# Six input slots at the start, a split copy of the sample's v, state columns written by ScalarE, and reordered calls in a fused encoder layer

**Profile.** The page is one execution under the profiler, slowest core; times in us unless marked ns, Lnnn a source line. Parts: engine busy times, 40 slices in busy tenths (PEclk is TensorE's granted clock), DMA queues, the critical chain, the costliest instruction groups (busy, mean ns, idle before and its releaser), DMA issues.

```text
span 884.9 us, 15823 instructions; the slowest of 8 cores (877.9 to 884.9 us)
## 1 busy us (share of the span) xinstructions
PE 783.9 (89%) x4875; PEld 453.1 (51%) x4918; DVE 573.7 (65%) x1007; ACT 509.5 (58%) x945; POOL 244.1 (28%) x303
## 2 busy tenths in 40 slices
PE   1487898997887397899999999999999999999995
PEld 1243443443444254466666544467777777754442
DVE  3297999899886188688888611157887887841111
ACT  2278899688866288677676511146666666641111
POOL 2020313013011232345555400024444444421000
PEclk9999999999998889899999999999999999999998
DMA  8696062262442666678887383334434434203333
GB/s 183 163 202 106 26 166 53 59 177 49 107 87 39 126 146 118 142 126 141 131 134 127 90 176 48 48 49 73 65 56 73 64 57 73 49 9 49 57 59 52
DMA packets 31891, 83.07 MB, mean 94 GB/s; under 512 B 11968, under 2 KB 12864, under 8 KB 30912
## 3 DMA queue, kind: packets, MB, share of 16 engines
q0 software_dynamic: 15216, 56.14, 39.4%
q1 hardware_dynamic: 16592, 25.91, 9.3%
HBM read 99.73 MB, written 20.62 MB: 136 GB/s over the span
## 4 chain that ended last, share of the span: by engine, by line
PE 67%; DVE 8%; issue 8%; ACT 7%; DMA 6%; POOL 1%; SPq 0%; DVEq 0%; ACTq 0%; POOLq 0%
PE ps L996 35%; PE ps L1030 20%; DMA sb_xio<-x 4%; PE ps L649 4%; PE ps L729 3%; PE ps L1000 3%; DVE sb_arena L1544 1%; DMA sb_cst<-cst 1%; DVE sb_xio L1723 1%; PE ps L991 1%; ACT sb_hn2T L1172 1%; PE ps L660 1%; POOL sb_arena L440 1%; DVE sb_arena L1715 1%; DVE sb_arena L1617 1%
## 5 line engine op out<-in xcount | busy, mean ns | idle before, releaser
L996 PE MATMUL ps<-sb_hn2T,sb_xio 128*128 128x343 bf16 (+1 forms) x2304 | 354.7, 311 | 8.3 <-DVE sb_arena L2009 6.1
L2009 DVE SCALAR_TENSOR_TENSOR sb_arena<-ps,sb_cst,sb_arena 128x341 f32<-128x341 f32 (+2 forms) x576 | 305.4, 590 | 61.4 <-ACT sb_arena L1470 61.0
L996 PEld LDWEIGHTS ps<-sb_hn2T,sb_xio 128*128 128x128 bf16 x2304 | 222.6, 99 | 119.9 <-issue 11.8
L1470 ACT ACTIVATE sb_arena<-ps,sb_cst 128x341 f32<-128x341 f32 (+2 forms) x288 | 186.4, 654 | 115.4 <-PE ps L1000 44.2
L500 POOL TENSOR_TENSOR sb_arena<-sb_arena 128x342 bf16<-128x342 f32 x144 | 131.0, 911 | 226.3 <-ACT sb_arena L1451 177.2
L1030 PE MATMUL ps<-sb_r,sb_arena 128*128 128x512 bf16 x799 | 175.2, 379 | 0.9
L1030 PEld LDWEIGHTS ps<-sb_r,sb_arena 128*128 128x128 bf16 x816 | 79.8, 98 | 95.9
L2035 DVE SCALAR_TENSOR_TENSOR sb_bc<-ps,sb_smf,sb_bc 128x1024 f32<-128x1024 f32 x17 | 21.8, 1284 | 155.4 <-ACT sb_smf L1497 155.4
L649 PE MATMUL ps<-sb_arena,sb_r 128*128 128x512 bf16 (+1 forms) x471 | 97.8, 364 | 7.5 <-ACT sb_arena L1077 3.3
L1492 ACT ACTIVATE sb_xio<-ps 128x1024 bf16<-128x1024 f32 x17 | 17.4, 1023 | 142.8 <-PE ps L1030 142.8
L1451 ACT ACTIVATE sb_arena<-sb_arena 128x342 f32<-128x342 f32 x144 | 70.8, 496 | 4.0 <-DVE sb_arena L2009 3.8
(11 more groups left out here) (122 smaller groups left out, 649.9 us busy)
## 6 DMA issues: line engine op xcount, KB each, us to landing
sb_xio<-w_up POOLq DMA_DIRECT2D x48, 512.0 KB, 6.1
sb_xio<-x SPq DMA_DIRECT2D x17, 512.0 KB, 6.8
sb_xio<-x POOLq DMA_DIRECT2D x17, 512.0 KB, 6.3
y<-sb_xio SPq DMA_DIRECT2D x17, 512.0 KB, 3.7
y<-sb_bc POOLq DMA_DIRECT2D x17, 512.0 KB, 5.4
sb_r<-w_down POOLq DMA_DIRECT2D x12, 512.0 KB, 7.2
sb_r<-w_in POOLq DMA_DIRECT2D x4, 1024.0 KB, 13.0
h<-sb_hn2T SPq DMA_DIRECT2D x9, 256.0 KB, 3.3
```

Source lines behind the costliest of these rows:

```text
L996: m = pe.matmul(bk[:, 0:n + 2], lhsT=wup[j % 3][:, kt, hb * 128:(hb + 1) * 128], rhs=hn2T[:, kt, t0:t0 + n + 2], start=(kt == 0), stop=(kt ...
L1470: act.activation(out=acc[:, 0:nq], in_=B[BANK[u] + i][:, 0:nq], func=AF.Identity, scale=C("wcf", 1, cc * 3), bias=C("bcf", 1, cc)).then_in ...
L2009: dve.scalar_tensor_tensor(out=acc[:, 0:nq], in0=bk[:, tap:tap + nq], scalar=C("wcf", 1, cc * 3 + tap), in1=acc[:, 0:nq], op0=ALU.mult, op ...
```

**Old kernel.**

- time, median of 3 runs: 888.02 us (887.24 to 888.71)
- profiled execution, time / span of its slowest core: 885.99 us / 884.9 us
- spans of the 8 cores: 877.9 to 884.9 us
- busy: TensorE / VectorE / ScalarE / GpSimd: 89% / 65% / 58% / 28% of the span
- chain that ended last: PE 67%, DVE 8%, issue 8%, ACT 7%, DMA 6%, POOL 1%

**Task.**

```python
def layer(x, h0, conv_prev, ffn_prev, reset_first, ...):
    hn = rmsnorm(x, g_pre1)
    z = hn @ w_in                                    # gate_a | xa | u | v
    xa_c, new_conv = causal_dwconv(xa, conv_prev, w_conv_a, b_conv_a)
    h, h_last = rg_lru(xa_c, h0, w_r, b_r, w_i, b_i, lam, reset_first)
    ya = rmsnorm(h * gelu(gate_a), g_out_a)
    vn = layernorm(v, g_v, b_v)                      # also an output, for the sample
    yb = rmsnorm(spatial_gate(u, vn, w_s, b_s), g_out_b)
    x = x + rmsnorm(concatenate([ya, yb]) @ w_o, g_post1)
    hn2 = rmsnorm(x, g_pre2)
    up = hn2 @ w_up
    upc, new_ffn = causal_dwconv(up, ffn_prev, w_conv_f, b_conv_f)   # width 3
    f = (gelu(upc[..., :D_FF]) * upc[..., D_FF:]) @ w_down
    return x + rmsnorm(f, g_post2), h_last, new_conv, new_ffn, vn
```

**Modification.** The first six input tiles get a slot of their own: the three slots of the mixer's result are used for tiles 3 to 5 until the result needs them. `pool_vs` is split in two, so that other calls can stand between the copy of v and the products for the output. The state columns are copied into the bank by ScalarE after the piece's product, and the identity product, the identity's buffer and its load are gone. All orders of calls in the mixer are new.

```diff
-    xi = [xio[:, n, :] for n in range(NXI)]
+    xi = [xio[:, n, :] for n in range(NXI + NXO)]
+    def x_slot(t):
+        return t if t < NXI + NXO else t % NXI
+    def x_landed(t):
+        return 16 * (1 if t < NXI + NXO else t // NXI)
     def sp_load(t):
-        if t >= NXI:
-            sp.wait_ge(v_xn, NORM[(1, t - NXI)] + 1)
-        sp.dma_start(out=xi[t % NXI], in_=x_d[ROW[t], :, :]).then_inc(m_x[t % NXI], 16)
+        if t >= NXI + NXO:
+            sp.wait_ge(v_xn, NORM[(1, t - NXI - NXO if t < 2 * NXI + NXO else t - NXI)] + 1)
+        sp.dma_start(out=xi[x_slot(t)], in_=x_d[ROW[t], :, :]).then_inc(m_x[x_slot(t)], 16)
     def sp_a():
         sp_load(0)
-        sp_gpre()
         sp_load(1)
         sp_load(2)
+        sp_gpre()
         sp_load(3)
         sp_load(4)
         sp_cst()
...
         sp_store(7)
+        sp_gvb()
         sp_store(8)
...
-        sp_store(11)
-        sp_gvb()
-        sp_h2(12)
...
-        sp.wait_ge(p_wo, 17)
-        sp.wait_ge(p_ss, 10)
-        sp.wait_ge(p_tr, 34)
-        sp.wait_ge(v_ys, 40)
-        sp.dma_start(out=ident[:, :], in_=ident_d[:, :]).then_inc(m_id, 16)
...
         pool.tensor_copy(out=vnb[0][:, :], in_=vf).then_inc(l_vb, 1)
+
+    def pool_vs2():
         pool.wait_ge(m_gv, 32)
         pool.tensor_tensor(out=vo, in0=vf, in1=gvb[:, :], op=ALU.mult).then_inc(l_vs, 1)
...
     def pool_a():
-        pool_ws()
         pool_ident()
         pool_win(1)
+        pool_ws()
+        pool_win(0)
+        pool_tp(0, 0)
+        pool_wri()
+        pool_win(2)
         pool_win(3)
-        pool_wri()
-        pool_tp(0, 0)
-        pool_win(0)
...
         pool_tp(4, 0)
+        pool_wup_first(0)
+        pool_wup_first(1)
         pool_tp(4, 1)
         pool_tp(4, 2)
+        pool_acc(2, 2)
+        pool_vs()
         pool_tp(4, 3)
-        pool_wup_first(0)
-        pool_vs()
-        pool_wup_first(1)
+        pool_acc(2, 3)
+        pool_vs2()
         pool_acc(3, 0)
         pool_acc(3, 1)
         pool_unit(0, 0, 0)
...
     def pe_a():
-        pe_c1()
-        pe_c2()
         pe_norm(1, 0)
         pe_norm(1, 1)
         pe_norm(1, 2)
         pe_norm(1, 3)
+        pe_norm(1, 4)
         pe_xa(0, 0)
         pe_xa(0, 1)
+        pe_c1()
         pe_xa(0, 2)
+        pe_c2()
         pe_xa(0, 3)
+        pe_v(0, 0)
...
     def pe_unit(h, j, p):
...
-        if withS:
-            o = _off["ffnst"]
-            for bk, cc in ((bg, j), (bl, 24 + j)):
-                pe.matmul(bk[:, n + 2:n + 134].rearrange("p (a b) -> p a b", a=2)[:, :, 0:2], lhsT=ident[:, :],
-                          rhs=cst[:, o + cc * 4:o + cc * 4 + 4].rearrange("p (a b) -> p a b", a=2), start=True,
-                          stop=True)
...
     def act_post(k, s):
...
+        else:
+            act.wait_ge(v_xn, NORM[(1, NXI + t)] + 1)
...
     def act_t0(h, j, p):
...
             act.wait_ge(p_up, 2 * u + i + 1)
+            if h == 1 and p == 2:
+                o = _off["ffnst"] + cc * 4
+                n = PIECES[p][1]
+                act.activation(out=B[BANK[u] + i][:, n + 2:n + 134].rearrange("p (a b) -> p a b", a=2)[:, :, 0:2],
+                               in_=cst[:, o:o + 4].rearrange("p (a b) -> p a b", a=2), func=AF.Copy).then_inc(a_st, 1)
+                act.wait_ge(a_st, 2 * j + i + 1)
```

More of the change, by code:

```diff
@@ L215, in S @@
         return sem(name)
-    m_cst, m_bc, m_gpre, m_gv, m_id, m_idb, m_ws, m_wri, m_vns, m_osm, m_gp2, m_h2, m_h2l, m_y = [S("m_" + n) for n in (
-        "cst", "bc", "gpre", "gv", "id", "idb", "ws", "wri", "vns", "osm", "gp2", "h2", "h2l", "y")]
-    m_x = [S("m_x%d" % n) for n in range(NXI)]
+    m_cst, m_bc, m_gpre, m_gv, m_idb, m_ws, m_wri, m_vns, m_osm, m_gp2, m_h2, m_h2l, m_y = [S("m_" + n) for n in (
+        "cst", "bc", "gpre", "gv", "idb", "ws", "wri", "vns", "osm", "gp2", "h2", "h2l", "y")]
+    m_x = [S("m_x%d" % n) for n in range(NXI + NXO)]
     m_ac = [S("m_ac%d" % n) for n in range(NXO)]
@@ L757, in pe_a @@
         pe_norm(1, 3)
+        pe_norm(1, 4)
         pe_xa(0, 0)
         pe_xa(0, 1)
+        pe_c1()
         pe_xa(0, 2)
+        pe_c2()
         pe_xa(0, 3)
-        pe_norm(1, 4)
+        pe_v(0, 0)
+        pe_v(0, 1)
+        pe_v(0, 2)
+        pe_v(0, 3)
+        pe_ri(0, 0)
+        pe_norm(1, 5)
+        pe_norm(1, 6)
+        pe_s(0, 0)
+        pe_s(0, 1)
+        pe_ri(0, 1)
+        pe_u(0, 0)
+        pe_s(0, 2)
+        pe_u(0, 1)
+        pe_u(0, 2)
         pe_g(0, 0)
@@ L816, in pe_a @@
         pe_u(1, 2)
+        pe_wo(0, 2)
+        pe_norm(1, 9)
+        pe_g(1, 1)
+        pe_g(1, 2)
+        pe_g(1, 3)
+        pe_norm(1, 10)
+        pe_ri(1, 2)
+        pe_ri(1, 3)
+        pe_norm(1, 11)
         pe_u(1, 3)
-        pe_norm(1, 11)
-        pe_v(2, 0)
-        pe_v(2, 1)
         pe_norm(2, 0)
@@ L823, in pe_a @@
         pe_xa(2, 1)
+        pe_norm(2, 1)
+        pe_v(2, 0)
+        pe_v(2, 1)
+        pe_v(2, 2)
         pe_ss(1, 1)
+        pe_v(2, 3)
         pe_wo(0, 3)
-        pe_ss(1, 0)
         pe_xa(2, 2)
         pe_xa(2, 3)
+        pe_ss(1, 0)
         pe_ri(2, 0)
-        pe_norm(2, 1)
         pe_norm(2, 2)
+        pe_g(2, 0)
+        pe_g(2, 1)
         pe_ri(2, 1)
-        pe_v(2, 2)
-        pe_v(2, 3)
         pe_wo(1, 0)
         pe_s(2, 0)
-        pe_g(2, 0)
-        pe_g(2, 1)
+        pe_s(2, 1)
+        pe_s(2, 2)
+        pe_u(2, 0)
+        pe_u(2, 1)
+        pe_u(2, 2)
+        pe_norm(1, 12)
+        pe_wo(1, 1)
+        pe_s(2, 3)
         pe_g(2, 2)
         pe_g(2, 3)
+        pe_ri(2, 2)
+        pe_u(2, 3)
+        pe_ri(2, 3)
         pe_norm(2, 3)
[L842 to L850, removed]
+        pe_wo(1, 2)
         pe_norm(1, 13)
-        pe_wo(1, 2)
         pe_norm(1, 14)
-        pe_u(2, 2)
+        pe_ss(2, 1)
+        pe_v(3, 0)
+        pe_v(3, 1)
         pe_norm(1, 15)
-        pe_u(2, 3)
+        pe_wo(1, 3)
+        pe_v(3, 2)
+        pe_norm(2, 4)
+        pe_v(3, 3)
         pe_xa(3, 0)
+        pe_ss(2, 0)
         pe_xa(3, 1)
         pe_xa(3, 2)
-        pe_ss(2, 1)
-        pe_wo(1, 3)
         pe_xa(3, 3)
-        pe_ss(2, 0)
-        pe_norm(2, 4)
+        pe_wo(2, 0)
         pe_g(3, 0)
-        pe_g(3, 1)
-        pe_g(3, 2)
-        pe_g(3, 3)
+        pe_norm(2, 5)
         pe_ri(3, 0)
-        pe_norm(2, 5)
         pe_ri(3, 1)
-        pe_wo(2, 0)
-        pe_norm(2, 6)
         pe_wo(2, 1)
[L875 to L887, removed]
         pe_s(3, 0)
@@ L891, in pe_a @@
         pe_u(3, 1)
-        pe_u(3, 2)
+        pe_norm(2, 6)
+        pe_g(3, 1)
+        pe_g(3, 2)
+        pe_g(3, 3)
+        pe_ri(3, 2)
+        pe_ri(3, 3)
+        pe_norm(2, 7)
+        pe_wo(2, 2)
+        pe_norm(1, 16)
         pe_s(3, 2)
         pe_s(3, 3)
+        pe_u(3, 2)
+        pe_norm(2, 8)
         pe_u(3, 3)
+        pe_xa(4, 0)
         pe_xa(4, 1)
+        pe_xa(4, 2)
+        pe_v(4, 0)
         pe_ss(3, 1)
-        pe_norm(2, 10)
-        pe_xa(4, 2)
+        pe_wo(2, 3)
+        pe_ss(3, 0)
         pe_xa(4, 3)
-        pe_ss(3, 0)
+        pe_s(4, 0)
+        pe_norm(2, 9)
+        pe_s(4, 1)
+        pe_u(4, 0)
+        pe_u(4, 1)
         pe_ri(4, 0)
         pe_ri(4, 1)
+        pe_u(4, 2)
+        pe_u(4, 3)
+        pe_s(4, 2)
+        pe_s(4, 3)
+        pe_wo(3, 0)
+        pe_norm(2, 10)
         pe_g(4, 0)
@@ L1199, in act_a @@
         act_xa(0, 2)
-        act_sq1(1, 1)
         act_xa(0, 3)
         act_sq1(1, 2)
-        act_r1(1, 1)
+        act_sq1(1, 3)
         act_r1(1, 2)
-        act_sq1(1, 3)
+        act_rv(0, 0)
         act_r1(1, 3)
-        act_gate(0, 0)
-        act_gate(0, 1)
-        act_gate(0, 2)
-        act_gate(0, 3)
+        act_vn(0, 0)
+        act_vn(0, 1)
+        act_rv(0, 1)
+        act_vn(0, 2)
+        act_vn(0, 3)
         act_ri(0, 0)
@@ L1215, in act_a @@
         act_mu(0, 0)
-        act_rv(0, 0)
-        act_rv(0, 1)
-        act_vn(0, 0)
-        act_vn(0, 1)
-        act_vn(0, 2)
-        act_vn(0, 3)
-        act_xa(1, 0)
+        act_gate(0, 0)
+        act_gate(0, 1)
+        act_gate(0, 2)
+        act_sqb(0, 0)
+        act_gate(0, 3)
         act_ri(0, 2)
+        act_ri(0, 3)
         act_ex(0, 2)
-        act_ri(0, 3)
         act_ex(0, 3)
         act_mu(0, 1)
-        act_sqb(0, 0)
+        act_rv(1, 0)
         act_sqb(0, 1)
+        act_vn(1, 0)
+        act_vn(1, 1)
         act_sq1(2, 0)
+        act_rv(1, 1)
         act_rgl(0, 1)
@@ L1233, in act_a @@
         act_rge(0, 1)
+        act_vn(1, 2)
         act_sqa(0, 0)
         act_sqa(0, 1)
-        act_xa(1, 1)
-        act_sq1(2, 1)
-        act_rv(1, 0)
-        act_r1(2, 1)
+        act_vn(1, 3)
+        act_xa(1, 0)
         act_rgl(0, 0)
         act_rge(0, 0)
-        act_vn(1, 0)
-        act_vn(1, 1)
+        act_xa(1, 1)
         act_xa(1, 2)
         act_xa(1, 3)
+        act_sq1(2, 1)
         act_sq1(2, 2)
+        act_sq1(2, 3)
+        act_r1(2, 1)
+        act_r1(2, 2)
+        act_r1(2, 3)
+        act_post(0, 0)
```

(362 more changed lines are left out.)

254 lines of the change are left out of this document (96 added, 158 removed), and 38 rows, old and new, of tables (NORM_SEQ, RING_SEQ).

**Forecast.** TensorE was taken to bound the channel mixer, while in the mixer it idles for waits. 888 - 10 (identity products) - 7 (start) - 6 (end of mixer) = 865 us, range 850 to 880; faster 0.89.

**Outcome.** Change in run time: -2.7%.

| | before | after |
|---|---|---|
| time, median | 887.63 us | 865.7 us |
| ratio, with its 95% interval | | 0.9725 [0.9664, 0.9786] |
| the same pair measured again | 887.37 us | 859.26 us, ratio 0.9676 [0.9647, 0.9704] |
| profiled execution, time / span of the slowest core | 885.99 / 884.9 us | 858.34 / 857.3 us |
| spans of the 8 cores | 877.9 to 884.9 us | 851.7 to 857.3 us |

By the ratios, the change made the kernel faster by 24 us in the first measurement and by 29 us in the second. The first has the wider interval because in two of its executions cores 0 and 1 ran at a granted clock of 0.95 and took 861 to 865 us, while the other six needed 857 us or less, and the ratios leave out executions like one of 932 us, in which cores 4 to 7 ran at 0.87 to 0.90, though the medians count them.

What follows compares the result with a forecast made beforehand.

Steps and rivals of the forecast that it cites:

- The state columns: Channel mixer: identity products cost TensorE 12.04 us, 0.50 for each of 24 units; ScalarE hides 48 copies; 10 us off.
- The end of the mixer: End of mixer: gains issued earlier (GpSimd waits 4.62 us for them) and first w_up loads out of the way give 6 us.
- the other half of the forecast's step: End of mixer: first w_up loads out of the way, counted with the earlier gains in one 6 us.
- The six slots: Start: tiles 3, 4 and cst go out at once; 7 us saved of the 11.07 us load of cst.
- The reordering: Mixer between 45 and 280 us: new orders, not sizeable from the rows, put at zero, give or take 10 us.
- The way to the slower side: Mixer: calls too early in in-order lists stall engines; five blocks losing 5 us each take back 23 us; slower 0.08.
- a wait on ScalarE's two-step work: Last third: any wait of TensorE on the two-step ScalarE work, on top of the five blocks, would make 893 us.

**Why the total was right, and which of its terms were not.**

The forecast was 865 us, in the range 850 to 880; the kernel took 865.7 us (887.6 before), and 859.3 us when measured again. The forecast was a sum of three terms: 10 us for taking the identity products off TensorE, 7 us for the six input slots at the start, and 6 us for the wait at the end of the mixer, with nothing for the reordering in between.

The main cause of the gain is two items taken off the path of the engine that bound its stage. Without the fp32 identity products on TensorE's stream, and nothing else changed, the kernel took 9.4 us less. With only the accumulating load of tile 12 moved ahead of GpSimd's wait for the v gains it took 9.2 us less. The six input slots alone gave 3.1 us. A kernel with these three edits and the old orders took a ratio of 0.9759 to the kernel before, the changed kernel 0.9676: the difference, 7.4 us with about 4 us to either side, is the worth of the new orders, and which of the moved calls earn it stays open.

By stages, at the median of the eight cores, the change gave 8.3 us in the last third (10 forecast), lost 3.8 us at the start (7 gained in the forecast), gave 7.0 us between the first projection and the first unit of the channel mixer (zero in the forecast), and 15.2 us from there to the first down-projection, where the mixer ends (6 forecast). So that 865 came so close to 865.7 is luck: the start was 11 us worse than forecast, the end of the mixer 9 us and the middle 7 us better, and in the second measurement the medians lie 28 us apart and not 23.

**The state columns: right (10 us forecast, 9.4 measured).** The step was that TensorE bounds the last third, that 24 units lose about 0.4 of their 0.50 us for fp32 products there, and that ScalarE hides the copies. With this part alone the stage from the first to the last sample columns went from 192.9 to 184.6 us on each of the eight cores, 0.35 us for each unit; TensorE stayed busy for all of a window of 187 us, and the copies took 178 ns each on an engine with room. The products were small (4 columns) but their weights were not: in the kernel before, the fp32 load of the identity took twice as long as a bf16 one:

```profile
L991 PEld LDWEIGHTS ps<-sb_cst,sb_arena x96: 187/190/192, 587.5 to 778.7; 128*128 128x128 f32 x96
```

```profile
L996 PEld LDWEIGHTS ps<-sb_hn2T,sb_xio x32: 95/96/98, 288.5 to 292.9; 128*128 128x128 bf16 x32
```

The Trainium skill, page "TensorE: Matmul & The Clock Gate", section "Weight-path perf modes — Fast Weight Load (FWL) and DoubleRow", says that the fast weight load is on for 128 weights unless the type is FP32. The 190 ns against 96 ns agree with that, though no run here separates it from other costs of fp32 weights.

**The end of the mixer: the mechanism was right, the size too small (6 us forecast; 9.2 measured with one load moved, 15.2 in this stretch with the whole change).** The step was that GpSimd waits for the v gains, and that the accumulating load of tile 12 and with it ScalarE wait behind it. The forecast took the 4.62 us that the gains' load itself lasts as GpSimd's wait, but GpSimd stood idle for 13.99 us, because SyncE issued that load only at 287.28 us. Nor was it the first unit's products that waited, which TensorE had begun at 288.5 us; it was the transpose of tile 12, and ScalarE's first tap of that unit. What had to be read was when the load of tile 12 could have gone out: at 282.2 us, when its tile was ready, and not at 295.8. These 13.6 us became a wait of 12.79 us on TensorE, and after it the granted clock was 0.69 for the next 8.7 us. With only the load moved ahead of the two products the kernel took 9.2 us less; the rest of the wait came back as one of 4.72 us for the next weights, with a clock of 0.77 behind it. The changed kernel keeps the load behind the products and issues the gains early, at 241.12 us. Putting the gains' load back to its late place there brought a wait of 11.53 us back and cost about 6 us. The changed kernel also issues the first w_up loads earlier, the other half of the forecast's step; with the three edits and the old orders TensorE waited 2.9 to 5.2 us for them on seven of eight cores, in the changed kernel 2.2 to 2.8 us on three, but no run moved them alone.

**The six slots: the mechanism was wrong (7 us forecast, 3.1 measured).** This is the step that failed. The forecast took 7 of the 11.07 us that the chain spends in the load of cst (238 KB of small constants) as saved once cst needn't wait for a slot. But the DMA engines were full to 30 us, so an earlier issue did not bring an equally early landing. With the six slots alone cst was issued 16.7 us earlier, took 25.50 us instead of 11.07, and landed 2.2 us earlier; the first projection moved by 2.2 us, and by 2.9 at the median of the eight cores. The forecast had the line that says so (4.20 us of work for TensorE and a DMA share of 1.00 from 15 to 30 us) and discounted it too little. The Trainium skill, page "DMA: Bandwidth & Descriptors", section "Issuing engines are not separate DMA queues", states that DMAs of all issuing engines run on the same 16 DMA engines and interleave; the trace agrees, as the load of cst, on SyncE's queue, shared them with the loads of the input tiles, nine of them issued by 21 us, and with GpSimd's loads of w_in, and took more than twice as long. In the whole change even the 3.1 us are lost again, and more.

**The reordering: put at zero, give or take 10, measured 7.0 us in its own stretch and 7.4 in all.** It was inside the allowance, and the forecast said that it couldn't size it. The 7.4 us hide a loss: in the changed kernel the first projection starts at 40.0 us, 6.5 us later than in the kernel with the same slots and the old orders. The traces put 4.3 us of that down to ScalarE's new order, which squares tiles 4 and 5 before it finishes tile 3, and the rest to tile 4, which VectorE and TensorE now serve ahead of the first projection; no run put either back. Against the same kernel the stretch from the first projection to the first unit gained 8.0 us and the next, to the first down-projection, 5.3, at the median of the eight cores.

**The way to the slower side did not come.** It was five blocks that lose 5 us each to calls that stand too early, for 890 us, or 893 with a wait on ScalarE's two-step work. Such calls were there, at the start. The stage with the two-step work took 184.6 us on every core, with the old orders as with the new, and TensorE's wait on VectorE in the units was 6.1 us in all before and 4.3 and 6.7 us in two profiles of the changed kernel, so the two-step work of ScalarE cost nothing that can be seen.

**What to carry to other kernels.**

A DMA that is last in the chain while the DMA engines are full is priced by when its bytes can arrive, not by when it was issued; ask what would be moved later to let it come earlier. A wait in an in-order list is priced from the moment at which the calls behind it were ready, so look for that moment on the engine that makes their input, and then subtract the shorter waits that the long one hides. Small products with wide fp32 weights on the binding engine are worth moving to an engine with idle time, as long as the banks in flight cover the extra step.

**What the runs showed that I had not expected.**

- Three edits, each measured alone (the state columns by ScalarE, the load of tile 12 ahead of the wait, the six slots), added up: 9.4 + 9.2 + 3.1 = 21.7 us, and 21.4 together, with 3 us of interval to either side. They act in three stages that follow one another.
- Short waits stood ahead of a lower clock: on the slowest core of the changed kernel TensorE waited 3.52 us up to 299.5 and 2.45 us up to 313.7 us. The granted clock was 1.00 from 300.0 to 313.7 us, with TensorE busy 11.26 of 13.70 us, and 0.74 from 313.7 to 320.3 us, where it was busy all the time. The first 32 matmuls after the second wait took 6.50 us; another 32 of a unit, started at 320.44 us, took 4.84.
